# Moving the activation buffer h 64 bytes off the weight ring, with slots that choose their offset

**Profiler page.** One profiled execution on the slowest core, in us unless ns is written; L12 is line 12 of the kernel. 1 busy time (PEld: TensorE's weight loads), 2 busy tenths in 40 slices (PEclk: granted clock), 3 DMA queues, 4 the chain that ended last, 5 costly groups with the idle time before them and its releaser, 6 DMA issues.

```text
span 1932.4 us, 35840 instructions
## 1 busy us (share of the span) xinstructions
PE 1901.5 (98%) x13774; PEld 1805.6 (93%) x13774; DVE 1099.8 (57%) x1287; ACT 897.5 (46%) x1159; POOL 74.9 (4%) x103
## 2 busy tenths in 40 slices
PE   6999999999999999999999998999999999999998
PEld 6999999999999999999999888999999999988886
DVE  5555555645655466444554556666666666755545
ACT  5444445444544455443434455454444554544443
POOL 4600000000000000000000000000000000000000
PEclk9999999999999999999999998999999999999999
DMA  6655655566555655565665754666666666565554
GB/s 206 197 174 165 181 172 172 174 175 175 170 179 170 177 166 180 170 191 190 185 191 190 256 177 142 182 183 181 183 184 183 179 182 183 182 214 190 192 189 141
DMA packets 166294, 351.35 MB, mean 182 GB/s; under 512 B 12916, under 2 KB 13517, under 8 KB 165581
## 3 DMA queue, kind: packets, MB, share of 16 engines
q1 hardware_dynamic: 165005, 344.40, 58.5%
q10 hardware_dynamic: 848, 4.79, 0.6%
q0 software_dynamic: 368, 1.09, 0.2%
HBM read 348.12 MB, written 2.12 MB: 181 GB/s over the span
## 4 chain that ended last, share of the span: by engine, by line
issue 59%; PE 39%; SPq 0%; POOLq 0%; DVE 0%; DMA 0%; ACT 0%; POOL 0%; DVEq 0%; ACTq 0%
PE ps L1112 12%; PE ps L1114 12%; PE ps L1113 12%; PE ps L1174 1%; PE ps L1247 1%; PE ps L1224 0%; PE ps L1182 0%; DMA raw<-in_w_in 0%; POOLq L446 0%; PE ps L1223 0%; SPq L387 0%; POOL stat L447 0%; SPq L389 0%; PE ps L1230 0%; SPq L381 0%
## 5 line engine op out<-in xcount | busy, mean ns | idle before, releaser
L813 DVE TENSOR_TENSOR w_lo<-raw,w_hi 128x1024 fp32r<-128x1024 f32 x638 | 781.9, 1229 | 721.4 <-ACT w_hi L517 718.3
L517 ACT ACTIVATE w_hi<-raw 128x1024 fp32r<-128x1024 f32 x640 | 676.3, 1059 | 841.7 <-PE ps L1114 681.8
L1112 PE MATMUL ps<-h_hi,w_hi 128*128 128x256 f32 x3200 | 908.3, 284 | 0.0
L1114 PE MATMUL ps<-h_hi,w_lo 128*128 128x256 f32 x3200 | 905.7, 283 | 0.0
L1113 PE MATMUL ps<-h_lo,w_hi 128*128 128x256 f32 x3200 | 905.7, 283 | 0.0
L1112 PEld LDWEIGHTS ps<-h_hi,w_hi 128*128 128x128 f32 x3200 | 614.5, 192 | 0.5
L1113 PEld LDWEIGHTS ps<-h_lo,w_hi 128*128 128x128 f32 x3200 | 614.5, 192 | 0.5
L1114 PEld LDWEIGHTS ps<-h_hi,w_lo 128*128 128x128 f32 x3200 | 614.3, 192 | 0.0
L1286 PE MATMUL ps<-w_hi,ks_hi 128*128 128x512 f32 x448 | 176.0, 393 | 0.2 <-DVE ks_lo L809 0.2
L1290 PE MATMUL ps<-w_lo,ks_hi 128*128 128x512 f32 x448 | 175.1, 391 | 0.0
L1286 PE MATMUL ps<-w_hi,ks_lo 128*128 128x512 f32 x448 | 138.7, 391 | 0.0
(11 more groups left out here) (166 smaller groups left out, 1381.0 us busy)
## 6 DMA issues: line engine op xcount, KB each, us to landing
raw<-in_w_in SPq DMA_DIRECT2D x288, 512.0 KB, 3.7
raw<-in_w_up SPq DMA_DIRECT2D x176, 512.0 KB, 4.1
raw<-in_w_down SPq DMA_DIRECT2D x88, 512.0 KB, 4.6
raw<-in_w_branch_m SPq DMA_DIRECT2D x32, 512.0 KB, 4.7
raw<-in_w_branch_a SPq DMA_DIRECT2D x32, 512.0 KB, 4.6
raw<-in_w_out SPq DMA_DIRECT2D x32, 512.0 KB, 3.8
x<-in_x ACTq DMA_DIRECT2D x1, 2048.0 KB, 11.6
gm<-in_x SPq DMA_DIRECT2D x3, 512.0 KB, 6.5
```

The lines of the kernel that those rows point to most:

```text
L517: return nc.scalar.activation(out_ap, in_ap, ACT.Copy, scale=scale)
L813: nc.vector.tensor_tensor(w_lo[:, slot, :], raw[:, slot, :], w_hi[:, slot, :].bitcast(F32), ALU.subtract).then_inc(lo_done, 1)
L1112: nc.tensor.matmul(out_ap, stat_hi, mov_hi, start=start, stop=False, skip_group_check=True)
L1114: return nc.tensor.matmul(out_ap, stat_lo, mov_hi, start=False, stop=stop, skip_group_check=True)
```

**Timings so far.**

| | before |
|---|---|
| time, median of 3 | 1935.09 us |
| the profiled execution: time; span | 1934.15 us; 1932.4 us |
| TensorE matmul (PE) busy | 1901.5 us (98%), 13,774 instructions |
| TensorE weight load (PEld) busy | 1805.6 us (93%) |
| VectorE (DVE) busy | 1099.8 us (57%) |
| ScalarE (ACT) busy | 897.5 us (46%) |
| HBM read and written over the span | 181 GB/s |
| granted TensorE clock, mean | 0.996 of full speed |

**Task.**

```python
h = rmsnorm(x, g_pre_mix[l])
proj = h @ w_in[l]                                  # 2048 -> 16400
...                                                 # mLSTM (hm) and differential attention (ha)
y_m = (jax.nn.sigmoid(m_o) * hm) @ w_branch_m[l]    # 2048 -> 2048
y_a = ha.reshape(B, S, A_WIDTH) @ w_branch_a[l]     # 2048 -> 2048
g_m, g_a = jnp.split(jax.nn.sigmoid(merge), 2, axis=-1)
mix = (g_m * y_m + g_a * y_a) @ w_out[l]            # 2048 -> 2048
x = x + rmsnorm(mix, g_post_mix[l])
h = rmsnorm(x, g_pre_ffn[l])
u = causal_dwconv(h @ w_up[l], ffn_conv_w[l], ffn_conv_b[l])   # 2048 -> 11264
gate, val = jnp.split(u, 2, axis=-1)
y = (jax.nn.gelu(gate, approximate=True) * val) @ w_down[l]    # 5632 -> 2048
x = x + rmsnorm(y, g_post_ffn[l])
```

**Patch.**

`h_hi` and `h_lo` become two halves of one tensor `h` behind a pad of 16 words (64 bytes per partition), so `h` starts 64 bytes later relative to the ring, mod 128 bytes. `h` ends with 16 more words, so what is declared behind it (`hm`, `ha`) keeps its offset mod 128. A pad of 64 bytes before `ks_hi` moves `ks` by 64 bytes. Slots of `w_hi` and `w_lo` get 32 more words, and a unit's two halves of 512 words are written at one of three places: AWAY (as before), LEVEL (both 64 bytes later), TURN (the first half 64 bytes later, the second 128). Units of `unit_tokens` use LEVEL. Units of `unit_channels` use AWAY, except that in the first unit of a chunk and at listed units of the mix stage (those behind matmuls of the heads among them) they use TURN. Rows units use AWAY, but for the first unit of the output and of the down projection, which uses TURN.

```diff
+PITCH = UNIT + 32
+AWAY, LEVEL, TURN = (0, 512), (16, 528), (16, 544)
+TURNS_AT = (0, 8, 25, 28, 32, 35, 40, 48, 52, 56, 59)
+def lanes_mix(u):
+    u %= U_MIX
+    return LEVEL if u // UNITS_CHUNK in (2, 5) else TURN if u in TURNS_AT else AWAY
+def lanes_chunk(u):
+    return TURN if u % UNITS_CHUNK == 0 else AWAY
...
-        w_hi = sb("w_hi", [P, RING, UNIT], F32R)
-        w_lo = sb("w_lo", [P, RING, UNIT], F32R)
-        h_hi = sb("h_hi", [P, KT, T], F32R)
-        h_lo = sb("h_lo", [P, KT, T], F32R)
+        w_hi = sb("w_hi", [P, RING, PITCH], F32R)
+        w_lo = sb("w_lo", [P, RING, PITCH], F32R)
+        sb("h_shift", [P, 16])
+        h = sb("h", [P, 2 * KT * T + 16], F32R)
+        h_hi, h_lo = (h[:, i * KT * T:(i + 1) * KT * T].rearrange("p (k t) -> p k t", t=T) for i in range(2))
...
+        sb("ks_shift", [P, 16], stack=branch)
         ks_hi = sb("ks_hi", [P, RING, T], F32R, stack=branch)
...
+        def in_lanes(part, slot, lanes):
+            if lanes is TURN:
+                return part[:, slot, :].rearrange("p (a c) -> p a c", a=2)[:, :, 16:528]
+            return part[:, slot, lanes[0]:lanes[0] + UNIT].rearrange("p (a c) -> p a c", a=2)
...
-                copy(w_hi[:, slot, :], raw[:, slot, :]).then_inc(hi_done, 1)
+                copy(in_lanes(w_hi, slot, lanes), raw_halves(slot)).then_inc(hi_done, 1)
...
-                        c = kk * 512 + t * P
+                        c = lanes[kk] + t * P
...
-                                     w_hi[:, slot, kk * 512:kk * 512 + 512], w_lo[:, slot, kk * 512:kk * 512 + 512],
+                                     w_hi[:, slot, LEVEL[kk]:LEVEL[kk] + 512], w_lo[:, slot, LEVEL[kk]:LEVEL[kk] + 512],
...
+                at = TURN if first and u == 0 else AWAY
...
-                        ins = nc.tensor.matmul(o, a, hi[:, n * 512:n * 512 + 512],
+                        ins = nc.tensor.matmul(o, a, hi[:, at[n]:at[n] + 512],
```

More of the change, by code:

```diff
@@ L310, in build_layer @@
         gm_rows = gm[:].rearrange("p (b k) t -> p b (k t)", b=TB)
-        h_units = [part[:].rearrange("p k t -> p (k t)").rearrange("p (s c) -> p s c", c=UNIT) for part in (h_hi, h_lo)]
+        h_units = [h[:, 16 + i * KT * T:16 + (i + 1) * KT * T].rearrange("p (s c) -> p s c", c=UNIT) for i in range(2)]
         def half_of(tensor, b, h):
@@ L335, in last_split, with raw_halves @@
             hi, lo = (w_hi, w_lo) if u < RING else (h_units[0], h_units[1])
-            return hi[:, u % RING, :], lo[:, u % RING, :]
+            return hi[:, u % RING, 0:UNIT], lo[:, u % RING, 0:UNIT]
+        def in_lanes(part, slot, lanes):
+            if lanes is TURN:
+                return part[:, slot, :].rearrange("p (a c) -> p a c", a=2)[:, :, 16:528]
+            return part[:, slot, lanes[0]:lanes[0] + UNIT].rearrange("p (a c) -> p a c", a=2)
+        def raw_halves(slot):
+            return raw[:, slot, :].rearrange("p (a c) -> p a c", a=2)
         def next_tile(u, first, last):
@@ L517, in copy, with split, split_ahead @@
                 return nc.scalar.activation(out_ap, in_ap, ACT.Copy, scale=scale)
-            def split(n4, n, slot):
+            def split(n4, n, slot, lanes):
                 scalar.wait_ge(raw_loaded[slot], n4 * 16 + 16)
                 scalar.wait_ge(pe_done, n + 1)
-                copy(w_hi[:, slot, :], raw[:, slot, :]).then_inc(hi_done, 1)
-            def split_ahead(turn, per_turn, base, u):
+                copy(in_lanes(w_hi, slot, lanes), raw_halves(slot)).then_inc(hi_done, 1)
+            def split_ahead(turn, per_turn, base, u, lanes):
                 u += LOOKAHEAD
-                split(turn * (per_turn // RING) + (base + u) // RING, turn * per_turn + (base + u), u % RING)
+                split(turn * (per_turn // RING) + (base + u) // RING, turn * per_turn + (base + u), u % RING, lanes(u))
             def banks(lo, n, k):
@@ L567, in _ @@
             scalar.wait_ge(chan_ready, 1)
-            split(0, 0, 0)
+            split(0, 0, 0, lanes_mix(0))
             norm_tiles(0, C_GPM)
             for u in range(1, LOOKAHEAD):
-                split(0, u, u)
+                split(0, u, u, lanes_mix(u))
             scalar.wait_ge(gates_psum, 1)
@@ L597, in _ @@
                 for u in range(U_MIX):
-                    split_ahead(g, U_MIX, BASE_MIX, u)
+                    split_ahead(g, U_MIX, BASE_MIX, u, lanes_mix)
                     if u == 7:
@@ L681, in _ @@
                 for u in range(U_BR):
-                    split_ahead(g, U_BR, BASE_BR, u)
+                    split_ahead(g, U_BR, BASE_BR, u, lanes_chunk)
                     if u == 7:
@@ L705, in turn @@
                         if not last:
-                            split_ahead(g, per_turn, base, u)
+                            split_ahead(g, per_turn, base, u, lambda _: AWAY)
                         elif u + LOOKAHEAD < per_turn:
@@ L745, in first_up_split @@
                 scalar.wait_ge(raw_loaded[u], BASE_UP // RING * 16 + 16)
-                copy(w_hi[:, u, :], raw[:, u, :]).then_inc(hi_done, 1)
+                copy(in_lanes(w_hi, u, lanes_chunk(u)), raw_halves(u)).then_inc(hi_done, 1)
             output_squares(0, 0)
@@ L777, in up_turn @@
                 for u in range(U_UP):
-                    split_ahead(g, U_UP, BASE_UP, u)
+                    split_ahead(g, U_UP, BASE_UP, u, lanes_chunk)
                     if u == 0 and not first:
@@ L809, in stt, with split, split_ahead @@
                 return nc.vector.scalar_tensor_tensor(out=out_ap, in0=in0, scalar=scalar, in1=in1, op0=op0, op1=op1)
-            def split(n, slot):
+            def split(n, slot, lanes):
                 vec.wait_ge(hi_done, n + 1)
-                nc.vector.tensor_tensor(w_lo[:, slot, :], raw[:, slot, :], w_hi[:, slot, :].bitcast(F32),
-                                        ALU.subtract).then_inc(lo_done, 1)
-            def split_ahead(turn, per_turn, base, u):
+                nc.vector.tensor_tensor(in_lanes(w_lo, slot, lanes), raw_halves(slot),
+                                        in_lanes(w_hi, slot, lanes).bitcast(F32), ALU.subtract).then_inc(lo_done, 1)
+            def split_ahead(turn, per_turn, base, u, lanes):
                 u += LOOKAHEAD
-                split(turn * per_turn + (base + u), u % RING)
+                split(turn * per_turn + (base + u), u % RING, lanes(u))
             def norm_tiles(count, gain, halfway=None):
@@ L851, in _ @@
             ins.then_inc(wif_ready, 1)
-            split(0, 0)
+            split(0, 0, lanes_mix(0))
             norm_tiles(0, C_GPM)
             for u in range(1, LOOKAHEAD):
-                split(u, u)
+                split(u, u, lanes_mix(u))
             vec.wait_ge(lam_loaded, 16)
@@ L1057, in _ @@
             residual(1, 0, x1, x1_ready)
-            split(BASE_UP, 0)
-            split(BASE_UP + 1, 1)
+            split(BASE_UP, 0, lanes_chunk(0))
+            split(BASE_UP + 1, 1, lanes_chunk(1))
             normed(1, xn, x1, TB)
-            norm_tiles(KT, C_GPF, lambda: split(BASE_UP + 2, 2))
+            norm_tiles(KT, C_GPF, lambda: split(BASE_UP + 2, 2, lanes_chunk(2)))
             def value_head(g):
@@ L1117, in ready, with unit_channels @@
                 pe.wait_ge(lo_done, n + 1 + RING)
-            def unit_channels(u, pair, a_hi_t, a_lo_t):
+            def unit_channels(u, pair, a_hi_t, a_lo_t, lanes):
                 slot = u % RING
@@ L1213, in _ @@
                     else:
-                        unit_channels(u, c % 2, h_hi, h_lo)
+                        unit_channels(u, c % 2, h_hi, h_lo, lanes_mix(u))
                     if u == 17:
@@ L1275, in _ @@
                     ready(g * U_BR + (BASE_BR + u))
-                    unit_channels(u, (2, 0, 1)[c], *((h_hi, h_lo), (hm_hi, hm_lo), (ha_hi, ha_lo))[c])
+                    unit_channels(u, (2, 0, 1)[c], *((h_hi, h_lo), (hm_hi, hm_lo), (ha_hi, ha_lo))[c], lanes_chunk(u))
             def rows_unit(u, b, first, last, banks=range(2)):
@@ L1289, in rows_unit @@
                         if part is ks_hi:
-                            nc.tensor.matmul(o, a, lo[:, n * 512:n * 512 + 512],
+                            nc.tensor.matmul(o, a, lo[:, at[n]:at[n] + 512],
                                              start=False, stop=False, skip_group_check=True)
@@ L1343, in _ @@
                     ready(g * U_UP + (BASE_UP + u))
-                    unit_channels(u, u // UNITS_CHUNK, h_hi, h_lo)
+                    unit_channels(u, u // UNITS_CHUNK, h_hi, h_lo, lanes_chunk(u))
             def down_banks(half):
```

**Predicted.** TensorE, busy 98% of the span, was taken as the bound. Some 8,800 h matmuls gaining 6.7 ns (59 us), less under 1 us for hm and ha and 3 us for late starts, gave 1878 us, 8 in 10 between 1866 and 1902.

**Effect.** Change in run time: -1.7%.

The changed kernel takes 1901.18 us (median of 4 runs, 1900.45 to 1902.67) against 1934.88 us for the kernel before (median of 4 runs), a ratio of 0.9827 with a 95% interval of 0.9809 to 0.9844. That is 33.7 us less, where 57 us were forecast.

The account below looks back on a forecast made before the run.

Parts of the forecast that it names:

- TensorE's pace is the time: Whole kernel: TensorE is busy 98% of the span, without gaps in the up and down stage, so matmul pace sets the time.
- h goes from 120.0 ns to hm's 113.3 ns by the 64 bytes: Matmuls of h chunks: moved 64 bytes off the ring, some 8,800 gain 6.7 ns each, 59 us.
- The rival: h matmuls: hm's pace comes from its place or what ran before; h gets slower, about 1994 us; chance of slower 0.05.
- The halves put level cost 12 matmuls at 120.0 ns each: About 66 units of h: the half put level, 12 matmuls each, stays at 120.0 ns and gains nothing.
- The level halves in hm and ha chunks cost under 1 us: hm and ha chunks: 8 level halves of 12 matmuls lose 6.7 ns a matmul, under 1 us.
- 3 us for places where the fast pace starts late: h units behind tokens and head matmuls: the fast pace starts late there, 3 us taken off the gain.
- Token and rows units: a few us either way: Token units keep their relative place and ks moves: at most a few us faster or slower.

**Why the prediction was right about the pace, and wrong about what a TURN unit costs.**

The forecast was 1878 us, between 1866 and 1902 us; 1901.18 us were measured, inside the range by 0.8 us. That it is inside owes more to the width of the range than to the sum, which priced one term at a quarter of what it cost. The terms themselves add up to 55 us (59 less 1 less 3), so about 1880 us; 2 us of the 57 have no term. The main cause of the gain is the relative place of two operands of TensorE: with h 64 bytes off the ring (mod 128) its matmuls can run at 113.3 ns instead of 120.0 ns. The main cause of the shortfall is the TURN units (first half level with h, second half 64 bytes off again). All but one of the 74 start a slower pace, which in most cases holds for their second half and the two units behind: the changed kernel without them took 1876.83 us.

- **TensorE's pace is the time.** Right. Before and after, matmuls fill the stretches read in the up and the down stage without a gap at full granted clock, and the instruction counts are equal. VectorE and ScalarE took the two-piece patterns into their slack: their busy time is 1098.1 and 898.7 us, against 1099.8 and 897.5 us.
- **h goes from 120.0 ns to hm's 113.3 ns by the 64 bytes.** Right as a mechanism. Without TURN the up stage holds 885 matmuls in 100 us, 835 before. With the slots' new pitch alone and h left level, the kernel took 1931.68 us and no unit of h ran faster than 2.84 us, so the place of h is what makes the pace possible. With h moved alone, a unit took 2.72 us right from the kernel's start. It is the place relative to the weights that counts: where a TURN unit puts weights level with the moved h, the matmuls are back at 120 ns. The rival had two parts. That hm's pace belongs to hm is out. That what ran before a matmul sets its pace came true in part: not as the 1994 us of a lasting slow-down, but as the 117.8 ns below.
- **The halves put level cost 12 matmuls at 120.0 ns each, about 80 ns a TURN unit.** This is the step that failed: it let the cost end with those 12 matmuls. The level half itself does run at 120 ns, but the second half and the two units behind it, all 64 bytes off, run at 117.8 ns. In the up stage the first four units of a chunk took 2.85, 2.83, 2.82 and 2.72 us. Taking TURN out brought 24.4 us for 74 such units, 0.33 us each: four times the price. The forecast had priced 66 of them in chunks of h at 5.3 us and the 8 in hm and ha chunks at under 1 us; the rest, some 18 us, is most of the 23 us by which it was short.
- **The level halves in hm and ha chunks cost under 1 us.** Undersized for the same reason: these chunks ran at 2.72 us a unit before (2.74 the first of hm), and took 2.7 us more after; without TURN the 2.7 us are gone.
- **3 us for places where the fast pace starts late.** Right, in size too. In the kernel without TURN the units of h gave back 61.5 us, where 9,600 matmuls at 6.7 ns make 64. Behind the token units a unit still takes 2.83 us there, and behind the head matmuls that follow the next ones run at 113 ns.
- **Token and rows units: a few us either way.** Right: token units took 2.5 us more and rows units 1.9 us more. The forecast let the token units keep their pace, as they keep their place relative to h; with the 4224-byte slots they alternate between 2.79 and 2.74 us where they took 2.72. The slots' new pitch alone made token units 2.4 us and rows units 2.8 us slower, so it is the pitch that they depend on.

What the forecast missed is that at one offset there are two paces, and that what ran before can decide which. Two runs show it. With h moved alone, units at unchanged addresses took 2.72 us before the first token chunk and 2.83 us behind it, and the kernel took 1926.13 us, only 8.0 us less than before: in the profiled run the units of h gave back 24.7 us, and token, rows, hm and ha units took 17.2 us more. With slots of 4352 bytes in the changed kernel, the slow pace behind TURN lasted to the end of every chunk, 2.83 us a unit, and the kernel took 1926.65 us. So the 4224-byte pitch is the part of the change that brings the engine back to 113.3 ns, behind TURN on the step into the fourth slot, and TURN is the part that drives it out.

The forecast said that the change puts h where hm and ha are. That holds mod 128 bytes. By the declared sizes (16,384, 2308, 2592, 64 and 48 bytes between h and hm, each rounded up to 32), hm and ha lay 192 bytes behind the ring mod 256 in the kernel before, while the moved h lies 64 bytes behind slots of 4096 bytes, and behind slots 0 and 2 of 4224. With h moved alone, hm and ha came to lie at 64 too, and went from 2.72 to 2.83 us a unit; whether by that place or because the slow units of h ran before them is not shown. For the rows units the place mod 256 does count: in the same run they went from 2.75 to 2.80 us, with ks moved by 128 bytes against the ring.

The Trainium skill's page "TensorE: Matmul & The Clock Gate", Part 2: What happens when you issue a matmul, has the streamed operand and the weight load on two independent SBUF read ports, and says: "Loading the next tile's weights doesn't steal SBUF read bandwidth from the running matmul." From that one might expect the relative place of the two to be free. By the measurements it is not: with h 64 bytes further on, the same matmuls go from 120.0 to 113.3 ns. Whether the two reads get into each other's way no run here shows.

Left open: whether TURN's level half or the step of 128 bytes between its halves starts the slow pace, why the step into the fourth slot ends it, and what inside TensorE or SBUF keeps either pace going. Matmuls level with their weights are not enough to start it: in the kernel before, hm follows a whole chunk of h at 120.0 ns, and takes 2.74 us for its first unit and 2.72 us for every other. Not tried is h at 192 bytes mod 256, where hm and ha lay, with slots of 4096 bytes.

**What to carry to other kernels.**

Where TensorE is the bound and one loop of equal matmuls runs at two paces for different buffers, compare the buffers' addresses mod 128 and mod 256 bytes, and read the pace from distances of starts, not from mean durations. Price a disturbance by how long its effect lasts, unit by unit, not by the instructions that it touches: a level half of 12 matmuls slowed some 60 more. Test each part of a layout change alone: here the offset of h alone (with what lies behind it 128 bytes further on) gave 8.0 us, the pitch alone 2.5 us, everything but TURN 57 us, and TURN took 24 us back.

**What the runs showed of the hardware that was not expected.**

- Matmuls of 256 columns showed three steady paces at full clock: 120.0 ns with both operands level mod 128 bytes, and 113.3 or 117.8 ns with 64 bytes between them. In slots of 4096 bytes either of the last two lasted for whole chunks, until a token chunk or matmuls of the heads broke the stream; in slots of 4224 bytes the slower one ended at the fourth slot at the latest, where nothing started it anew.
- Such a state makes a kernel's time vary: with h moved alone 8 runs lay between 1907.28 and 1928.36 us, where the other kernels' runs lay within 4 us. Only one of these 8 was profiled; that the others differ by how often the stream falls back to 113.3 ns is inferred.
- With h level mod 128, the place mod 256 bytes shows too: in slots of 4224 bytes even slots took 2.88 us and odd ones 2.84 us.
- With h stationary and 512 weight columns moving it is the other way about: a unit took 2.72 us with the two level (the kernel before, and the changed kernel with slots of 4352 bytes) and 2.80 us with 64 bytes between them (h moved alone).
